# Delta rule: the inverse's first four doubling levels on packed 32x32 blocks, and a level's first product between an item's two token tiles

## The edit

Levels 1 to 4 work on the 32x32 diagonal blocks alone. VectorE packs the four diagonal blocks of each head and token tile into tiles of 128 partitions x 8 x 32 (`LB`, `TMb`), and each product of a level becomes 32 matmuls of 32x32 by 32x32, rotating over the four diagonal quarters of the array and over four PSUM banks. The turned forms of these tiles come from VectorE's 32x32 transpose instead of TensorE's. After level 4 the blocks are copied back into zeroed 128x128 tiles, and levels 5 and 6 go on with TensorE's transposes and 64x64 products as before. ScalarE's and VectorE's instructions around the small products cover both token tiles at once, in four pieces of 32 partitions. The step that turned a mask on TensorE ahead of the delta rule is gone; the masks come ready from memory. In `run`, a slot that ends in .5 puts a work's part between the item's two token tiles on TensorE: a level's first product (with the transposes at levels 5 and 6) stands there, its second product behind the item. ScalarE's and VectorE's slots stay.

```diff
+                        elif done < len(slots) and slots[done] == q - 0.5:
+                            g.pe_item(e, n, j, n == 0, (0,))
+                            while done < len(slots) and slots[done] < q:
+                                next(work)
+                                done += 1
+                            g.pe_item(e, n, j, n == 0, (1,))
...
-            e.wait_ge(pairs_turned, 1)
-            dve_.tensor_copy(pair_rows, wk[4][:, 0:P])
-            e.drain()
-
-        def rates_pe(e):
-            got(e, "lmask2")
-            pe_.matmul(wk[4][:, 0:P], lmask2[:, 0, :], ident[:], start=True, stop=True,
-                       is_transpose=True).then_inc(pairs_turned, 1)
...
+        bank8 = [b[:].rearrange("p (two h c) -> p two h c", two=2, h=8) for b in wk]
+        quarters = [slice(32 * i, 32 * i + 32) for i in range(4)]
+        SMALL = 4
...
+            def turns_until(l, t):
+                return zr + 2 * max(l - SMALL + 1, 1) + t + 1
...
+                for l in range(1, SMALL + 1):
+                    if l == 1:
+                        e.wait_ge(d_ltc, turns_until(l, 1))
+                    e.wait_ge(d_c, zc + 2 * l + 2)
+                    e.wait_ge(d_Tc, zl + 2 * l)
+                    for i in range(8):
+                        for n, q in enumerate(quarters):
+                            mm = pe_.matmul(bank8[n][q, 0, i, :], CTb[l % 2][q, i, :], TMb[q, i, :], start=True, stop=True)
+                    mm.then_inc(d_M, 2)
+                    yield
+                    e.wait_ge(d_Mc, zm + 2 * l + 2)
+                    for i in range(8):
+                        for n, q in enumerate(quarters):
+                            mm = pe_.matmul(bank8[n][q, 1, i, :], TRb[q, i, :], MMb[q, i, :], start=True, stop=True)
+                    mm.then_inc(d_T, 2)
+                    yield
...
+                for l in range(1, SMALL + 1):
+                    e.wait_ge(d_M, zm + 2 * l + 2)
+                    for n, q in enumerate(quarters):
+                        ins = act_.activation(MMb[q], bank8[n][q, 0], ACT.Copy)
+                    ins.then_inc(d_Mc, 2)
+                    yield
+                    yield
...
-                    e.drain()
-                    dve_.tensor_tensor(TM[t], LT[t], bc(pair_rows, 4), ALU.mult).then_inc(d_l, 1)
-                    e.drain()
-                    dve_.tensor_tensor(TM[t], bc(ident[:], 4), TM[t], ALU.subtract)
-                yield
...
+                dve_.memset(TMw, 0.0)
+                e.drain()
+                for q in quarters:
+                    ins = dve_.tensor_copy(LB[q], LTw[q, :, q])
+                ins.then_inc(d_l, 2)
+                yield
+                e.drain()
+                dve_.transpose(wgf[:, 5120:5376], wgf[:, 2816:3072])
+                dve_.tensor_tensor(TMb, LB, small_mask(PAIR_M), ALU.mult)
+                e.drain()
+                dve_.tensor_tensor(CTb[1], LTb, small_mask(1), ALU.mult).then_inc(d_c, 2)
+                dve_.tensor_tensor(TRb, LTb, small_mask(0), ALU.mult)
+                dve_.tensor_tensor(TMb, small_mask(EYE_M), TMb, ALU.subtract)
+                e.drain()
+                dve_.tensor_tensor(TRb, small_mask(EYE_M), TRb, ALU.subtract).then_inc(d_Tc, 2)
+                yield
...
+                for l in range(1, SMALL + 1):
+                    if l < SMALL:
+                        if l > 1:
+                            e.wait_ge(d_M, zm + 2 * l)
+                        dve_.tensor_tensor(CTb[(l + 1) % 2], LTb, small_mask(l + 1), ALU.mult).then_inc(d_c, 2)
+                    else:
+                        for t in range(TT):
+                            wide(l + 1, t)
+                    yield
+                    e.wait_ge(d_T, zm + 2 * l + 2)
+                    for n, q in enumerate(quarters):
+                        dve_.tensor_tensor(TMb[q], TMb[q], bank8[n][q, 1], ALU.subtract)
                     e.drain()
+                    if l < SMALL:
+                        dve_.transpose(wgf[:, 2560:2816], wgf[:, 5376:5632]).then_inc(d_Tc, 2)
+                    else:
+                        for q in quarters:
+                            ins = dve_.tensor_copy(TMw8[q, :, q], TMb[q])
+                        ins.then_inc(d_Tc, 2)
+                    yield
...
             levels = [first + 2 + i // 2 for i in range(2, 2 * NL)]
-            return ([first - later] + [first + 1, first + 2] + levels, [first, first + 1, first + 2] + levels)
+            by_tile = [first + 2 + i // 2 - (0, 0.5)[i % 2 == 0] for i in range(2, 2 * NL)]
+            return ([first - later] + [first + 1, first + 2] + by_tile, [first, first + 1, first + 2] + levels)
```

More of the change, by code:

```diff
@@ L2586, in build @@
         wgf = wg[:].rearrange("p a b -> p (a b)")
-        lmask2 = tg[:, 16:20, :].rearrange("p a b -> p (a b)").rearrange("p (l i) -> p l i", l=8)
+        masks = tg[:, 16:18, :].rearrange("p a b -> p (a b)")
+        wide_mask = {5: masks[:, 256:384], 6: masks[:, 384:512]}
         def conv_pool(e):
@@ L2715, in lmask_pool @@
                 e.wait_ge(*second.done(k, W_ROWS))
-            load(e, "lmask2", lmask2, t_in["lmask"])
+            load(e, "masks2", masks, t_in["masks2"])
         pool_steps.append(lmask_pool)
@@ L2728, in rates_dve @@
             dve_.tensor_tensor(k0, k0, per_head(kdec_s[:, 0:8], 8), ALU.mult)
-            e.wait_ge(pairs_turned, 1)
-            dve_.tensor_copy(pair_rows, wk[4][:, 0:P])
-            e.drain()
-        def rates_pe(e):
-            got(e, "lmask2")
-            pe_.matmul(wk[4][:, 0:P], lmask2[:, 0, :], ident[:], start=True, stop=True,
-                       is_transpose=True).then_inc(pairs_turned, 1)
-        pairs_turned, pair_rows = sem("pair_mask_turned"), lmask2[:, 7, :]
-        rates = Steps("rates", rates_pe, None, rates_dve, 1, (pairs_turned, 1))
+            got(e, "masks2")
+        rates = Steps("rates", None, None, rates_dve)
         NL = 7
@@ L2747, in build, with blocks_at, small_mask, corner @@
         LT, TM, TR, MM, CT = [[w4(2 * i), w4(2 * i + 1)] for i in range(5)]
-        DD = w4(10)
+        def blocks_at(c):
+            return wgf[:, c:c + 256].rearrange("p (h c) -> p h c", h=8)
+        CTb, TRb, LB, MMb = [blocks_at(2048), blocks_at(2304)], blocks_at(2560), blocks_at(2816), blocks_at(3072)
+        LTb, TMb = blocks_at(5120), blocks_at(5376)
+        TMw = wg[:, 2:4, :].rearrange("p a b -> p (a b)")
+        LTw, TMw8 = [wg[:, i:i + 2, :].rearrange("p a (h c) -> p (a h) c", h=4) for i in (0, 2)]
+        bank8 = [b[:].rearrange("p (two h c) -> p two h c", two=2, h=8) for b in wk]
+        quarters = [slice(32 * i, 32 * i + 32) for i in range(4)]
+        SMALL = 4
+        def small_mask(i):
+            return bc(masks[:, 32 * i:32 * i + 32], 8)
+        PAIR_M, EYE_M = 5, 6
+        UPPER, LOWER = slice(0, 64), slice(64, P)
+        def corner(o, t):
+            return bank4[2 * t + (o is LOWER)][o, :, 0:64]
         at_f = tg[:, 20:24, :].rearrange("p a b -> p (a b)")
@@ L2757, in k_t @@
             return tg[:, 8 + h, t * P:(t + 1) * P]
-        UPPER, LOWER = slice(0, 64), slice(64, P)
-        def corner(o, t):
-            return bank4[2 * t + (o is LOWER)][o, :, 0:64]
         def delta(b):
             hs = range(4 * b, 4 * b + 4)
-            z4, z2, zl, zm = 4 * b, 2 * b, 2 * NL * b, 2 * (NL - 1) * b - 2
-            zr = 2 * (NL - 1) * b - 2
+            z4, z2, zl, zm, zc = 4 * b, 2 * b, 2 * NL * b, 2 * (NL - 1) * b - 2, 2 * (NL - 1) * b - 2
+            zr = 2 * (NL - SMALL) * b - 2
+            def turns_until(l, t):
+                return zr + 2 * max(l - SMALL + 1, 1) + t + 1
             grown, scored, gram = (1, 2), (4, 0), (5, 3)
@@ L2795, in pe @@
                 yield
[L2797 to L2804, removed]
+                for l in range(1, SMALL + 1):
[14 more added lines that the diff above has]
+                    yield
+                for l in range(SMALL + 1, NL):
                     for t in range(TT):
-                        e.wait_ge(d_c, zl + 2 * l + t + 1)
                         e.wait_ge(d_Tc, zl + 2 * (l - 1) + t + 1)
+                        for j in range(4):
+                            mm = pe_.matmul(bank4[4 + t][:, j, :], TM[t][:, j, :], ident[:], start=True, stop=True,
+                                            is_transpose=True)
+                        mm.then_inc(d_lt, 1)
+                    for t in range(TT):
+                        e.wait_ge(d_c, zc + 2 * l + t + 1)
                         for j in range(4):
@@ L2813, in pe @@
                             else:
-                                mm = pe_.matmul(bank4[2 * t][LOWER, j, 0:64], CT[t][UPPER, j, LOWER], TM[t][UPPER, j, UPPER],
-                                                start=True, stop=True)
+                                mm = pe_.matmul(bank4[2 * t][LOWER, j, 0:64], CT[t][UPPER, j, LOWER],
+                                                TM[t][UPPER, j, UPPER], start=True, stop=True)
```

(51 more changed lines are left out.)

## The program it belongs to

```python
    q, k, v, g, beta = (chunks(t) for t in (q, k, v, g, beta))
    g = jnp.cumsum(g, axis=-1)
    kb = k * beta[..., None]
    vb = v * beta[..., None]
...
    diff = g[..., :, None] - g[..., None, :]
    decay = jnp.where(tri, jnp.exp(jnp.where(tri, diff, 0.0)), 0.0)
    lower = jnp.where(strict, jnp.einsum('bhncd,bhnsd->bhncs', kb, k) * decay, 0.0)
    eye = jnp.eye(c, dtype=q.dtype)
    tinv = lax.linalg.triangular_solve(eye + lower, jnp.broadcast_to(eye, lower.shape),
                                       left_side=True, lower=True, unit_diagonal=True)
    u = tinv @ vb
    w = tinv @ (kb * jnp.exp(g)[..., None])
```

## Where the time went without the edit

| | before |
|---|---|
| time, median of 3 | 2774.26 us |
| profiled execution, own time | 2774.86 us |
| its span | 2772.9 us |
| PE busy | 2752.0 us (99%) |
| DVE busy | 1718.6 us (62%) |
| ACT busy | 1350.8 us (49%) |
| PE on the chain that ended last | 94% |
| granted TensorE clock, 1690 to 1850 us of the span | 1.00 |

### Profiler output for the unedited kernel

One profiled execution on the slowest core, in us unless ns is written; L12 is line 12 of the kernel. 1 busy time (PEld: TensorE's weight loads), 2 busy tenths in 40 slices (PEclk: granted clock), 3 DMA queues, 4 the chain that ended last, 5 costly groups with the idle time before them and its releaser, 6 DMA issues.

```text
span 2772.9 us, 36801 instructions
## 1 busy us (share of the span) xinstructions
PE 2752.0 (99%) x14619; PEld 2335.7 (84%) x14619; DVE 1718.6 (62%) x2339; ACT 1350.8 (49%) x1978; POOL 54.2 (2%) x99
## 2 busy tenths in 40 slices
PE   9999999999999999999999999999999999999998
PEld 7888888888888888888888888888888888888887
DVE  5666676667664676655666687556656654466554
ACT  5465555654443444455654575445443433334343
POOL 1001000000000000000100000000000000000000
PEclk9999999999999999999999999999999999999999
DMA  8545445455546655555754445337555555555553
GB/s 329 191 157 206 177 169 180 173 190 184 196 160 196 216 187 189 169 183 209 274 211 152 152 156 179 122 138 277 180 188 183 195 201 195 197 183 194 186 196 136
DMA packets 78781, 523.84 MB, mean 189 GB/s; under 512 B 9688, under 2 KB 9920, under 8 KB 24096
## 3 DMA queue, kind: packets, MB, share of 16 engines
q1 hardware_dynamic: 71552, 489.83, 50.1%
q0 software_dynamic: 7072, 31.82, 3.2%
HBM read 513.20 MB, written 12.35 MB: 190 GB/s over the span
## 4 chain that ended last, share of the span: by engine, by line
PE 94%; ACT 2%; DVE 1%; DMA 1%; issue 1%; DVEq 0%; SPq 0%; ACTq 0%
PE acc L332 19%; PE acc L333 19%; PE acc L338 19%; PE wk L431 15%; PE wk L439 8%; PE acc L431 5%; PE acc L439 2%; PE wk L987 1%; PE wk L957 1%; DMA p<-in_x 1%; PE wk L681 1%; PE wk L809 1%; DVE w_lo L231 0%; ACT w_hi L225 0%; PE wk L971 0%
## 5 line engine op out<-in xcount | busy, mean ns | idle before, releaser
L231 DVE TENSOR_TENSOR w_lo<-w_raw,w_hi 128x1024 fp32r<-128x1024 f32 (+1 forms) x966 | 1090.1, 1171 | 780.2 <-ACT w_hi L225 777.8
L225 ACT ACTIVATE w_hi<-w_raw 128x1024 fp32r<-128x1024 f32 (+1 forms) x966 | 930.4, 1011 | 1075.7 <-PE acc L338 638.6
L332 PE MATMUL acc<-w_hi,h 128*128 128x512 f32 x1112 | 446.3, 401 | 1.8 <-ACT p L452 1.4
L431 PE MATMUL wk<-h,w_hi 128*128 128x512 f32 x1824 | 444.8, 391 | 0.0
L333 PE MATMUL acc<-w_hi,h 128*128 128x512 f32 x1112 | 434.1, 390 | 0.0
L431 PEld LDWEIGHTS wk<-h,w_hi 128*128 128x128 f32 x1824 | 335.1, 188 | 64.8
L332 PE MATMUL acc<-w_hi,f_hi 128*128 128x512 f32 x856 | 333.3, 389 | 0.0
L333 PE MATMUL acc<-w_hi,f_lo 128*128 128x512 f32 x856 | 333.1, 389 | 0.0
L338 PE MATMUL acc<-w_lo,h 128*128 128x512 f32 x1112 | 298.5, 390 | 0.0
L332 PEld LDWEIGHTS acc<-w_hi,h 128*128 128x128 f32 x1112 | 208.9, 188 | 46.2 <-ACT w_hi L225 1.9
L338 PEld LDWEIGHTS acc<-w_lo,h 128*128 128x128 f32 x1112 | 208.2, 188 | 45.4 <-DVE w_lo L231 1.7
(11 more groups left out here) (463 smaller groups left out, 2520.9 us busy)
## 6 DMA issues: line engine op xcount, KB each, us to landing
w_raw<-in_w_up_a SPq DMA_DIRECT2D x76, 1024.0 KB, 4.8
w_raw<-in_w_up_b SPq DMA_DIRECT2D x72, 1024.0 KB, 4.8
w_raw<-in_w_win SPq DMA_DIRECT2D x59, 1024.0 KB, 4.8
w_raw<-in_w_merge SPq DMA_DIRECT2D x32, 1024.0 KB, 4.9
w_raw<-in_w_down_a SPq DMA_DIRECT2D x32, 1024.0 KB, 4.7
w_raw<-in_w_down_b SPq DMA_DIRECT2D x32, 1024.0 KB, 4.8
w_raw<-in_w_win2g SPq DMA_DIRECT2D x24, 1024.0 KB, 4.8
w_raw<-in_w_down_a SPq DMA_DIRECT2D x24, 768.0 KB, 4.2
```

Source lines behind the costliest of these rows:

```text
L225: act_.activation(w_hi[:, s % SPL, a:b], w_raw[:, s % RAW, a:b], ACT.Copy).then_inc(hi_ready, 1)
L231: dve_.tensor_tensor(w_lo[:, s % SPL, a:b], w_raw[:, s % RAW, a:b], w_hi[:, s % SPL, a:b].bitcast(F32), ALU.subtract).then_inc(lo_ready, 1)
L332: pe_.matmul(o, self.tile(hi, kt, t), wh, start=kt == 0, stop=False)
L431: pe_.matmul(self.sets[n % 2][m][:, 0:2 * S], w_hi[:, s, c:c + P], h[:, kt0 + k, :, :].rearrange("p a b -> p (a b)"), start=kt0 + k == 0, ...
```

## Timing with the edit

Change in run time: -0.59%.

The kernel took 2757.41 us (median of 4 runs, 2757.18 to 2758.09) against 2773.72 us of the kernel before (median of 4): a ratio of 0.9941, 95% interval 0.9929 to 0.9952, or 16.3 us less.

A forecast was written before the change was run, and what follows sets the result against it. TensorE was taken to bound the kernel; 5.4 us from small levels, 1.8 from levels 5 and 6 and some tenths from the mask turn summed to 8 us saved. Forecast 2766.5 us, range 2759 to 2773.

The forecast's parts named there:

- The transposes: TensorE's transposes at a level from 2 to 5, put at 0.97 us, were to be gone from small levels.
- The price of a product: A small level's product of 64 instructions on TensorE was put at 1.3 us, 1.5 with breaking into the item.
- The break itself: Breaking into the item on TensorE was to add 0.2 us to each small product.
- the 20 ns: Assumed price of one packed small matmul on TensorE, beside 22 ns each for products of 32 columns.
- ScalarE's wait: TensorE's wait for ScalarE's copy, within the 1.55 us of a level's first product, was to go at small levels.
- That TensorE bounds the stretch: The levels' matmuls stand in TensorE's own stream between weight items, so their time adds to the end.
- A level of before: A level from 2 to 5 held TensorE for 3.92 us, level 1 for 2.95; four small levels 14.7 us.
- The dropped turn of a mask: Removing the mask turn was to give some tenths of a us.
- VectorE's update would fit into a token tile: VectorE's update at a small level was to end at about 2.4 us, within a token tile's 2.86 us.
- late by some tenths: Into level 5, with the copies back, VectorE's update might be late by some tenths of a us.
- Levels 5 and 6: Losing their wait and drawn-out second product was to save 0.7 and 0.2 us, 1.8 us for eight heads.
- The strongest way to the other side: Small matmuls no faster than 35 ns, products 2.2 us, updates 0.5 us late per level: about 2781 us; slower given 0.09.

## Afterwards

### Why the prediction had the direction and missed the size

The main cause of the measured gain of 16.3 us (2773.72 to 2757.41, ratio 0.9941, interval 0.9929 to 0.9952) is that a small level, levels 1 to 4 of the inverse, now holds TensorE for 1.8 us, where a level with its transposes held it for 4.06. TensorE sets the end, and 7.7 of the 8.2 us that each of the two blocks of four heads lost lie in these four levels. Counted with the new slots first, the 2.24 us of a level are about 0.57 for the slots (with them alone a level held TensorE for 3.48 us), 0.97 for the transposes and 0.69 for the two products, which now hold it for 0.91 us each and not 1.26. Level 1 had no transposes. Over both blocks that is about 4.6, 5.8 and 5.5 us; with 1.0 won at level 5 and 0.6 lost where VectorE is late for it, it comes to 16.3. In the other order the shares are different, since the three are not independent:

- **The transposes.** TensorE's eight transposes, 0.97 us at each of levels 2 to 4, are gone: 5.8 us for both blocks. The prediction had this, and it held. VectorE's transpose takes 0.45 us in its place, off TensorE's path.
- **The price of a product. This is the step that failed**, the term of the sum that was mis-sized. The prediction put a product's 64 instructions at 20 ns each, 1.3 us, and with 0.2 us for breaking into the item at 1.5. Measured, a product's rows last 0.75 us, the spacing of its instructions is 8.8 ns, 0.56 us for 64, and with about 0.35 for the break it holds TensorE for 0.91 us. Over 16 products that is 9.4 us less than forecast, and the time came out 9.1 us below the forecast. The break itself was put too low, by 0.15.
- **Where the 20 ns came from.** It was taken from a row of 32 instructions with 96 rows and 32 columns that lasts 0.70 us, 22 ns each. That quotient holds the 0.2 us that one instruction takes itself; without it the spacing is (0.70 - 0.197) / 31 = 16 ns. And that burst uses only two places of the array, as its loop says: with `s` at 32, `k` is 0 and 64.

```python
                            for k in range(0, P, 2 * s):
                                c = t * P + k
                                mm = pe_.matmul(bank[t][k:k + s, h, k + s:k + 2 * s], xqk[:, h, c:c + s],
                                                xqk[:, h, c + s:c + 2 * s], start=True, stop=True)
```

```profile
165.76 0.70 PE L1652 MATMUL wk<-tt 96*32 96x32 f32 x32
...
172.22 1.15 PE L1652 MATMUL wk<-tt 96*64 96x64 f32 x16
```

  These 16 ns are close to the 14.5 ns that the packed products took when their order used two quarters at a time. The 96 input rows are not what made that row dear: at `s` = 64, where `k` is 0 alone, 16 instructions with 96 rows in one place took 1.15 us, as 16 of 64x64 in one place did (1.14). What was missing is the step from two places to four, which halves it once more. The 64x64 rows of the kernel before, which the prediction also had, say the same: 16 instructions in one place took 1.14 us and 32 over two places 1.15 us; less the 0.22 us that one takes itself, that is 61 and 30 ns each. With half the columns and four places, that gives 61 / 2 / 4 = 7.6 ns, close to the 8.8 measured. With the packed instructions ordered so that one place works at a time, they took 27 ns each and the kernel 20.0 us more; with two, 14.5 ns and 5.0 us more.
- **The place between the tiles.** The prediction took ScalarE's wait out of a level at the size that the old slots showed (0.40 us), and that was right for the change as a whole. It did not ask what the wait would be with the packed work in the old place, which is what the new slots are worth. There ScalarE's four copies, 1.54 us, begin only when the whole product of 0.75 us is done, and nothing of TensorE's stands between the two products, so it waits 1.63 us a level. On top of that the granted clock fell to 0.50 for some microseconds behind three of four levels (1722.3 to 1727 us the first time), about 1.5 us lost each time. With the packed levels and the old slots the kernel took 2780.25 us, 6.6 us more than before the change. With the new slots and the old levels it took 2771.50 us, 2.2 less than before, ratio 0.9991 with an interval of 0.9981 to 1.0001. Alone the packing loses and the slots gain too little to be clear in the total (2.5 us by the trace's milestones); together they gain 16.3 us. Packing cuts the work and makes the gap; the slot fills the gap.

The rest of the prediction, point by point:

- That TensorE bounds the stretch was right: from one block's scores to the next block's is 8.2 us less, and twice that is the whole difference of the medians.
- A level of before was put at 3.92 us (2.95 for level 1), its rows added up. From its spacing, less the item's 5.44 us, it held TensorE for 4.06 (9.50 from turn to turn) and level 1 for 3.11 (8.55 from its first product to the turn of level 2), so four levels were 15.3 us and not 14.7: 1.2 us more to gain over both blocks.
- The dropped turn of a mask, put at some tenths, can't be told from the spread of 2.3 us with which the six profiled kernels reach the first block's scores.
- That VectorE's update would fit into a token tile, narrowly, was right: in the trace after, at level 1, it is complete 0.6 us ahead of the product that wants it. Into level 5 it was to be late by some tenths, and was, by 0.3 us.
- Levels 5 and 6, which keep their 64x64 products, were put at 0.9 us a block and gave 0.5, all of it at level 5: from its turn to level 6's took 8.99 us and before 9.50. From level 6's turn to the state's first product nothing was won (8.91 us, put to the same place, against 8.86).
- The strongest way to the other side, instructions that issue no faster than 35 ns, did not come: even in a single quarter of the array they came every 27 ns, and no small level's update was late.
- In one quarter of the array the small products' instructions came every 27 ns on average, rotating over four every 8.8. The Trainium skill's page "TensorE: Matmul & The Clock Gate" says in "Wait — 56ns, not 53.3ns?" that start to start never drops below about 25 ns, however few the columns. This case agrees where all matmuls lie in one quarter of the array (27 ns) and does not where they rotate over four (8.8 ns); the measurement decides. The Trainium skill's same page, in "Architectural detail: the array is 16× 32×32, not 1× 128×128", has 16 sub-arrays of 32x32, one of which can multiply while others still load weights; by that, the times of the three orders agree (27, 14.5 and 8.8 ns).

What stays open is, first, why the granted clock fell in the kernel with packed levels and old slots. It fell behind levels 2, 3 and 4 of each block and not behind level 1, though each had the same wait of 1.63 us. With only the slots changed it stayed at 1.00, so the old slots bring the fall. They bring the wait, and they also put two short products close together; no run here has the one without the other, so the wait as the cause is argued and not shown. Second, each quarter of the array writes its own PSUM bank, so the orders that used one quarter or two also used one bank or two at a time. In the 96x32 products both places write one bank and still come every 16 ns, so at two places the bank is not what counts; for four places no run has tried it.

### What to carry to other kernels

Price small matmuls by the part of the array each one occupies and by how many parts the order keeps busy: find in the profile the same shape in one place and in two, and scale from that pair. Before a row of another shape lends its price, take one instruction's own length off it and count the places that its order already uses. When an edit makes the bounding engine's piece of a ping-pong chain shorter, ask anew what covers the other engine's half: a wait that was 0.4 us can become 1.6, and then the placing of the work is worth more than the work saved. Put the first product where half an item still lies ahead of the second, and check that the update fits into the other half.

### What the runs showed of the hardware

- Matmuls of 32x32 by 32x32 in fp32, two instructions each, came every 27 ns in one quarter of the array, every 14.5 ns over two and every 8.8 ns over four. The gain from two quarters is 1.9 and from four 3.1. With 96 input rows and 32 columns over two places they came every 16 ns; 16 instructions of 96x64 in one place took 1.15 us and 16 of 64x64 took 1.14.
- TensorE's granted clock fell to 0.50, 1.2 GHz, in the kernel with packed levels and old slots, right after the second level's wait of 1.63 us and the short product behind it (0.95 on average from 1722.3 to 1723 us, 0.50 from 1723 to 1726, 0.83 from 1726 to 1727); it cost about 1.5 us each of six times. In that kernel the engine had been busy for 8.13 of the 11.30 us before the fall. In the kernel after, with no such waits, it was busy for 32.84 of 33.00 us (1707 to 1740) and the clock stayed at 1.00. The Trainium skill's page "TensorE: Matmul & The Clock Gate", in "Part 1: The HAM clock gate", describes such a gate with these two levels that follows the engine's activity; by that rule, the trace agrees.
- VectorE's four subtracts of a level took 1.74 us on 64 partitions each and 1.71 us on 32, with 256 elements in both. Half the partitions saved it nothing.
